# Two of the nine prefetched expert weight parts of each layer requested after the first row gather

## The edit

The program of the queue that requests weights (SyncE) waits for the landing of the layer's first gather before it requests the eighth and the ninth part. All requests behind them in its program come after that wait too.

```diff
                     load(l, q, u, j)
                 sp.wait_ge(M[l].out_over, M[l].base["out_over"] + 1)
+                sp.wait_ge(s.xg_in, 16)
                 for q in range(1, SLOTS - IN_RING):
                     load(l, IN_RING + q, 2 + ORDER[q][0], ORDER[q][1])
```

## The program it belongs to

```python
def moe_sublayer(x, ffn_norm, w_rg, b_rg, w_re, b_re, w_gate, w_up, w_down):
    return x + hierarchical_moe(rms_norm(x, ffn_norm), ...)

# hierarchical_moe: top-1 group of 4, top-2 of its 8 experts, for every token; then
def expert_block(args):          # xb: gathered rows of tokens, e: their expert
    xb, e = args
    h = jax.nn.silu(xb @ w_gate[e]) * (xb @ w_up[e])     # (1024, 512) each
    return h @ w_down[e]                                 # (512, 1024)
```

## Baseline

| what | value |
|---|---|
| median of 3 runs | 1514.45 us (1512.37 to 1515.69) |
| profiled execution: its own time, and its span | 1511.48 us, 1509.7 us |
| PE busy | 1439.8 us, 95% |
| DVE busy / ACT busy / POOL busy | 41% / 21% / 10% |
| chain that ended last, by engine | PE 80%, DMA 15% |
| queue of the weights (q1) | 433.35 MB, 68.9% of the DMA engines' time |
| DMA rate in 304 to 500 us and 500 to 720 us | 426 and 427 GB/s, share 1.00 and 1.01 |
| DMA rate in 288 to 304 us, before it | 62, 0, 62 and 66 GB/s by stretches of 4 us |
| granted clock of PE in 284:288, 288:292, 292:296, 296:300 us | 1.00, 0.69, 0.50, 0.95 |

### Its profile

The page is one execution under the profiler, slowest core; times in us unless marked ns, Lnnn a source line. Parts: engine busy times, 40 slices in busy tenths (PEclk is TensorE's granted clock), DMA queues, the critical chain, the costliest instruction groups (busy, mean ns, idle before and its releaser), DMA issues.

```text
span 1509.7 us, 18406 instructions
## 1 busy us (share of the span) xinstructions
PE 1439.8 (95%) x6811; PEld 645.1 (43%) x6811; DVE 615.3 (41%) x1265; ACT 310.0 (21%) x606; POOL 152.1 (10%) x191
## 2 busy tenths in 40 slices
PE   7999999899999999999989999998999999999997
PEld 5644555533333333333345666464333333333332
DVE  3488332533333333333334456143333333333333
ACT  2120430011211111111122366100211211211111
POOL 2425200000000000000004400000000000000000
PEclk9999999999999999999999989999999999999999
DMA  8300540499999999999900170416999999999993
GB/s 312 119 37 0 204 192 28 153 405 427 425 427 427 426 429 427 427 428 426 408 26 0 57 283 1 182 73 237 425 427 427 425 430 426 428 426 428 426 429 151
DMA packets 56811, 446.75 MB, mean 296 GB/s; under 512 B 19600, under 2 KB 20656, under 8 KB 32176
## 3 DMA queue, kind: packets, MB, share of 16 engines
q1 hardware_dynamic: 50992, 433.35, 68.9%
q0 software_dynamic: 4608, 8.40, 1.5%
q10 hardware_dynamic: 1152, 4.19, 0.7%
HBM read 448.01 MB, written 6.29 MB: 301 GB/s over the span
## 4 chain that ended last, share of the span: by engine, by line
PE 80%; DMA 15%; DVE 1%; ACT 1%; issue 1%; SPq 0%; POOL 0%; DVEq 0%; POOLq 0%; ACTq 0%
PE ps L1416 25%; PE ps L1161 16%; PE ps L1476 12%; PE ps L1437 9%; DMA ring<-in_w_gate_dram 6%; PE ps L1242 5%; PE ps L1185 2%; PE ps L1175 2%; PE ps L1198 2%; DMA ring<-in_w_up_dram 2%; DMA w_mix<-in_w_gate_dram 2%; DMA w_mix<-in_w_up_dram 2%; PE ps L1401 2%; DMA xn_dram<-buf 2%; PE ps L1425 1%
## 5 line engine op out<-in xcount | busy, mean ns | idle before, releaser
L1416 PE MATMUL ps<-ring,buf 128*64 128x512 f32 x1408 | 395.2, 601 | 13.9 <-DMA ring<-in_w_gate_dram 10.3
L1034 DVE TENSOR_TENSOR x_res<-x_res,ps 128x512 f32<-128x512 f32 x256 | 172.1, 688 | 294.9 <-PE ps L1437 294.0
L1161 PE MATMUL ps<-w_mix,buf 128*128 128x512 f32 (+3 forms) x704 | 250.3, 515 | 0.0
L1416 PE MATMUL ps<-w_mix,buf 128*64 128x512 f32 x640 | 218.6, 597 | 4.1 <-DMA w_mix<-in_w_gate_dram 3.6
L1416 PEld LDWEIGHTS ps<-ring,buf 128*64 128x64 f32 x1408 | 116.1, 137 | 207.4 <-issue 207.2
L1437 PE MATMUL ps<-buf 128*128 128x512 bf16 x768 | 195.7, 385 | 5.3 <-DVE x_res L1034 5.2
L1161 PEld LDWEIGHTS ps<-w_mix,buf 128*128 128x128 f32 x704 | 133.5, 192 | 106.9 <-issue 89.1
L1476 PE MATMUL ps<-ring,buf 128*64 128x512 f32 x704 | 155.9, 595 | 0.9 <-ACT buf L722 0.7
L1437 PEld LDWEIGHTS ps<-buf 128*128 128x128 bf16 x768 | 67.9, 99 | 141.2 <-issue 79.5
L1416 PEld LDWEIGHTS ps<-w_mix,buf 128*64 128x64 f32 x640 | 62.9, 136 | 91.5 <-issue 89.1
L1048 DVE SCALAR_TENSOR_TENSOR buf<-ps,gate_now,buf 128x512 f32<-128x512 f32 x64 | 48.0, 751 | 131.5 <-ACT buf L730 131.5
(11 more groups left out here) (154 smaller groups left out, 1197.7 us busy)
## 6 DMA issues: line engine op xcount, KB each, us to landing
ring<-in_w_gate_dram SPq DMA_DIRECT2D x44, 2048.0 KB, 24.2
ring<-in_w_up_dram SPq DMA_DIRECT2D x44, 2048.0 KB, 25.7
ring<-in_w_down_dram SPq DMA_DIRECT2D x44, 2048.0 KB, 26.9
w_mix<-in_w_gate_dram SPq DMA_DIRECT2D x20, 2048.0 KB, 23.7
w_mix<-in_w_up_dram SPq DMA_DIRECT2D x20, 2048.0 KB, 25.6
w_mix<-in_w_down_dram SPq DMA_DIRECT2D x20, 2048.0 KB, 27.5
w_mix<-in_w_out_dram SPq DMA_DIRECT2D x2, 4096.0 KB, 13.0
ring<-in_w_in_dram SPq DMA_DIRECT2D x1, 6144.0 KB, 27.0
```

The lines of the kernel that those rows point to most:

```text
L1034: V.tensor_tensor(x_res[:, t, cols], x_res[:, t, cols], ps[:, 6 + n % 2, :], ALU.add).then_inc(s.added, 1)
L1161: last = T.matmul(out, src[:, c, cols], w[:, c, lo:hi], start=c == 0, stop=c == CHUNKS - 1)
L1416: last = T.matmul(ps[CAP * u:CAP * u + CAP, 1 + part, :], xT[:, c, CAP * u:CAP * u + CAP], w[u][:, c, :], start=c == 0, stop=c == CHUNKS - 1)
```

## On the chip

Run time stayed within half a per cent, down by 0.25%.

| | before | with the change |
|---|---|---|
| median, 20 runs each | 1512.84 us (1508.98 to 1515.69) | 1509.64 us (1506.72 to 1511.72) |
| ratio to before, with its 95% interval | | 0.9975 [0.9968, 0.9982] |
| profiled execution: its own time, and its span | 1511.48 us, 1509.7 us | 1509.80 us, 1507.9 us |

The kernel is faster by 0.25%, or 3.8 us (0.0025 x 1512.84), with an interval of 2.7 to 4.8 us. The two medians themselves lie 3.2 us apart.

The account below looks back on a forecast made before the run. The weight stream was taken to bound each layer's expert stage; its gapless start gains 2.6 and 1.7 us, or 3.8 and 2.9 with the second gather hidden. Likeliest 5.3 us: 1514.45 - 5.3 = 1509.2 us, range 1505.0 to 1512.5.

Parts of the forecast that it names:

- The stream of weights bounds the stage: Expert stage, each layer: 96 weight parts of 2 MB at 4.9 us each; the moment the stream starts without a gap counts.
- The last store of rows is slow because of the two parts: Before the expert stage: the store issued at 274.58 takes 12.96 us beside two weight parts; without them it lands by about 278.
- The gather leaves 3.5 and 2.6 us earlier: First gather of layers 0 and 1: it then waits last for its indices, leaving at about 285.0 and 1026.0.
- Only the store is slowed by the parts: Ahead of the expert stage: the weights were charged to the store's 12.96 us; the gather was taken to land in 3.59 us.
- The clock, 1 us per layer, for TensorE alone: TensorE behind the first gather: idling less, its clock of 0.5 in 292 to 296 us should hold, helping TensorE alone.
- the start of the old stream (304 us): Layer 0 before the change: the tenth part, requested at 302.34, moves from about 304.0; the new gapless start is 2.6 us earlier.
- What is paid: Stretch that was idle: two parts and the second gather now move there, in layer 0 from 290.4 for 11.0 us.
- the second gather: Idle stretch before the gapless stream: 0.5 MB to move; if hidden in gaps, the gains are 3.8 and 2.9 us.
- From the stages to the medians: Whole kernel: the stages' likeliest gain of 5.3 us was taken straight off 1514.45, giving 1509.2 us.

## Review

### Why the prediction was right in the whole, and where a step missed

The change made the kernel faster by 3.8 us (ratio 0.9975 [0.9968, 0.9982], 1509.64 us beside 1512.84), and in a second comparison by 6.2 us (0.9959 [0.9939, 0.9979]); the forecast was 5.3 us and 1509.2 us. That the forecast time lies within 0.5 us of the measured one is partly luck: it started from 1514.45 us, the median of 3 runs, where 20 runs have 1512.84 us, and this offsets a gain that was put 1.5 us higher than the first one measured. The main cause: the last store of rows in each layer no longer shares the DMA engines with two 2 MB weight parts (3.5 us instead of 12.96), and the first gather, which leaves 3.5 and 2.6 us sooner for it, still travels without them. TensorE then uses up the first parts sooner and the two parts fill a stretch in which the DMA engines stood nearly idle, so the stream of weights, which bounds the expert stage, becomes gapless earlier. In two traces of either kernel the weight requests late in the stages (at about 725 and 1444 us) come 3.2 us (layer 0) and 2.6 us (layer 1) sooner after the last index write, the moment from which the first gather's row indices are ready.

- **The stream of weights bounds the stage, so its gapless start is what counts.** Shown. With the two parts requested 8.7 us later still, and TensorE starting as early as in the changed kernel, the late requests came 8.3 and 8.2 us later and the time was 1524.8 us, slower than before (1.0062 [1.0038, 1.0086]).
- **The last store of rows is slow because of the two parts, and lands about 3.4 us after its issue without them.** Right: 12.96 us beside the weights, 3.5 us without. From 271 to 288 us of the kernel before the rows' queue (q10) and the weights' queue (q1) moved this (packets, MB, share of the 16 engines' time):

```profile
q1 hardware_dynamic: 288, 4.19, 65.2%
q10 hardware_dynamic: 288, 1.05, 15.2%
```

  The store landed at 287.54 us, after both parts (requested at 271.01 and 271.38, 9.5 and 15.5 us to landing). The Trainium skill, "DMA: Bandwidth & Descriptors", section "Queues, rings and completion order", says that each DMA engine takes turns, packet by packet, between the queues that have work. The trace agrees that both queues move at once. Each moved 288 packets, those of the weights four times as large, which fits a small store that lands only when the large parts do.
- **The gather leaves 3.5 and 2.6 us earlier.** Right: 0.98 us after the last index write instead of 4.48, and 0.87 instead of 3.50.
- **Only the store is slowed by the parts.** The forecast charged the weights to the store alone and took the gather's 3.59 us as given. This came out because the added wait is for the gather's landing; a price for a gather beside the parts was in no term of the sum. When the parts waited for the stores alone, the gather took 6.4 and 7.5 us instead of 3.6 and 4.1, TensorE idled and its clock fell to 0.55, and the kernel took 1512.9 us, as before (0.9997 [0.9984, 1.0009]). Both transfers have to be free of weights.
- **The clock, 1 us per layer, for TensorE alone.** This step missed, in size and in its reach. From the first transposes of gathered rows to the first used-up part the kernel before takes 10.16 and 10.01 us, the changed one 8.68 and 8.67: 1.5 and 1.3 us (1.1 and 2.1 in the second traces). The rows of layer 0 before (transposes, then the first weight matmuls):

```profile
292.18 1.97 PE L1401 MATMUL ps<-const,buf 128*128 128x128 f32 x8 [4.66 <-DMA buf<-xn_dram,fetch]
294.17 8.16 PE L1416 MATMUL ps<-ring,buf 128*64 128x512 f32 x32
```

  And with the change:

```profile
292.38 1.16 PE L1402 MATMUL ps<-const,buf 128*128 128x128 f32 x8 [1.13 <-DMA buf<-xn_dram,fetch]
293.98 7.09 PE L1417 MATMUL ps<-ring,buf 128*64 128x512 f32 x32 [0.43 <-DVE buf L1013]
```

  And in the kernel before this delays the stream as well, since the tenth part is requested when TensorE has used up the first: with only TensorE kept busy until the gather lands, and no transfer moved, the late requests came 1.1 and 0.3 us earlier and the kernel took 1511.4 us (0.9982 [0.9967, 0.9997]). Kept busy about 2.5 us past the landing, it had the full clock too and gained nothing (1.0009 [0.9994, 1.0024]). The clock alone thus explains about 1.5 of the 5.8 us. The forecast's total didn't suffer, because it took the start of the old stream (304 us) with the low clock in it. The Trainium skill, "TensorE: Matmul & The Clock Gate", section "What's actually happening", has the array's clock low unless activity releases it. The traces agree: the granted clock was 0.50 in 292 to 296 us after an idle wait, and stayed 1.00 where the wait was filled with products or shortened to 1.1 and 1.6 us.
- **What is paid.** In kind right, one term mis-sized. The first part is used up 5.0 and 4.0 us sooner after the index write (18.28 to 13.26, 17.71 to 13.70), but the stream gains only 3.2 and 2.6 us (means), since the two parts (4.2 MB) and the second gather now fill the stretch that was idle. The forecast took the second gather as 0.5 MB and 1.2 us. The page of the kernel before has 8.40 MB for 32 gathers, 0.26 MB each in the mean, which is 0.6 us at 427 GB/s; with that the forecast's sum is 3.2 + 2.3 = 5.5 us, beside 5.8 us measured behind the index writes.
- **From the stages to the medians.** The forecast let nothing change ahead of the stages. The first timed gain, 3.8 us, is under the 5.4 us that the traces show behind the index writes (5.8 less 0.4 at the very end); the second, 6.2 us (3.2 to 9.2), agrees with either. Part of the rest may be lost in the first mixer. From the 160 products that start at about 95 us to the group that starts at about 208 us (94.66 to 207.77 before, 95.00 to 209.81 with the change) the four traces of kernels without an added wait take 110.9 to 113.5 us, the four with one 114.6 to 115.8 us, and the granted clock in 160 to 180 us is 0.83 to 1.00 in the former and 0.74 to 0.76 in the latter. The two sets don't overlap, and their means over these traces differ by over 2 us, though no instruction of this stretch was changed. How the added wait would act there is not shown, and with four traces on each side it stays open whether it does. The executions of the kernel before that were traced (1511.48 and 1508.98 us) are also quicker than its median.

### What to carry to other kernels

A prefetch that fits in an idle stretch can still cost time, when a small transfer that others wait for shares the engines with it; look at how long the small one takes beside the large one and alone (13.0 and 2.6 us here), and at every small transfer in the chain, not only the first. Before holding a prefetch back, count what it then pushes into the busy stream: here 5.0 us won at the first used-up part came to 3.2 us for the stream, and with the parts held back 8.7 us longer it was a loss. For effects of a few us in a kernel of 1,500, count from a mark just ahead of the change: that repeated within 0.5 us, where whole executions of one kernel spread over 7 us. Such a mark leaves out whatever happens ahead of it, so the timed runs stay the measure of the gain: 3.8 us in the first comparison, beside 5.4 us behind the marks.

### What the runs showed of the hardware

- An indirect gather (0.26 MB in the mean of 32) took 3.5 to 4.4 us from issue to landing with no weights in flight, 6.4 and 7.5 us beside the two parts when it was issued some way into them, and 10.7 to 11.7 us when issued 2 us after their request.
- TensorE's clock fell to half (1.2 of 2.4 GHz) for a stretch after each idle wait of 3.9 to 5.1 us for the first gather, and the 32 matmuls behind it took 7.8 to 9.0 us instead of 7.09. Where products filled the wait all but 1.3 and 1.7 us, it stayed at 1.00.
- The granted clock in 160 to 180 us of the same instructions was 1.00 in one trace, 0.83 in three and 0.74 to 0.76 in four, these last being all the traces of kernels with an added wait. The instructions behind it then end at other times in each execution.
